# Router logits with the transposed activations as the stationary operand, and an earlier fold in the Fourier stage

## What was changed

The logits are computed for one tile after its transposed copy: the eight 128x128 blocks of `hT` are the stationary operand and the router's weights (36 columns) move, so that the result has one row a token at once, in the same place in PSUM. The buffer `logits_T`, ScalarE's copies and the transposes of the logits are gone. In the Fourier stage VectorE's order becomes combined 0, 1, 2, fold 0, combined 3, 4, fold 1, combined 5, 6, fold 2, combined 7, fold 3 (before: combined 0 to 3, fold 0, combined 4, 5, fold 1, combined 6, 7, fold 2, fold 3).

```diff
             @block.scalar
...
-                    if router is not None and t % 2 == 1 and t > 1:
-                        copy_logits(t // 2 - 1)
-                if router is not None:
-                    copy_logits(T // 2 - 1)
...
             @block.tensor
             def _(pe):
-                def logits(q):
-
+                def logits(t):
                     pe.wait_ge(rl, 32)
-                    pe.wait_ge(ea, 2 * q + 2)
-                    pe.wait_ge(ed, 2 * q + 2)
-                    wait(pe, lc, q - 1)
+                    pe.wait_ge(ea, t + 1)
+                    pe.wait_ge(ed, t + 1)
                     for j in range(KT):
-                        last = nc.tensor.matmul(g.ps[0:LOGITS, 4 + q % 2, 0:2 * P], rw[:, j, :], hT[:, j, 2 * q * P:(2 * q + 2) * P], start=j == 0, stop=j == KT - 1)
-                    last.then_inc(lp, 1)
-
-                def by_token(q):
-                    pe.wait_ge(lc, q + 1)
-                    for t in (2 * q, 2 * q + 1):
-                        last = nc.tensor.transpose(g.ps[:, 6, t * LOGITS:(t + 1) * LOGITS], lt[:, q % 2, (t % 2) * P:(t % 2 + 1) * P], g.ident[0:LOGITS, 0:LOGITS])
-                    last.then_inc(lt_used, 1)
+                        nc.tensor.matmul(g.ps[:, 6, t * LOGITS:(t + 1) * LOGITS], hT[:, j, t * P:(t + 1) * P], rw[:, j, :], start=j == 0, stop=j == KT - 1)
...
                     last.then_inc(tr, 1)
-                    if router is not None and t % 2 == 0 and t > 0:
-                        logits(t // 2 - 1)
-                    if router is not None and t % 2 == 1 and t > 1:
-                        by_token(t // 2 - 1)
+                    if router is not None and t > 0:
+                        logits(t - 1)
                 if router is not None:
-                    logits(T // 2 - 1)
-                    by_token(T // 2 - 1)
+                    logits(T - 1)
...
             V.tensor_copy(keep[:], g.masks[:, M_GT * P:M_GT * P + 1])
             combined(0)
+            combined(1)
             for a in range(4):
                 if a < 3:
-                    combined(a + 1)
+                    combined(2 * a + 2)
                 folded(a)
+                if a < 3:
+                    combined(2 * a + 3)
```

More of the change, by code:

```diff
@@ L154, in norm_transpose @@
         hr, tr = g.sem(f"h_ready_{tag}"), g.sem(f"h_transposed_{tag}")
-        if router is not None:
-            lt = sb("logits_T", [LOGITS, 2, 2 * P])
-            lt_used = g.sem(f"logits_transposed_{tag}")
-            lp, lc = g.sem(f"logits_T_ready_{tag}"), g.sem(f"logits_T_copied_{tag}")
         by_feature = lambda t: g.ps[:, 2 * (t % 2):2 * (t % 2) + 2, :].rearrange("p a (j n) -> p (a j) n", n=P)
@@ L178, in squares @@
                     nc.scalar.activation(junk[:], x[:, t, :], ACT.Square, accum_out=ss[:, t:t + 1]).then_inc(ssr, 1)
[L180 to L183, removed]
                 squares(0)
@@ L2084, in on_vector, with combined @@
             first_row = slice(0, 1)
[L2086 to L2095, removed]
+            def combined(n):
+                t = tiles[n]
+                dve.wait_ge(gt[n % BUF], 16 * (n // BUF + 1))
+                for k in range(2):
+                    ins = V.scalar_tensor_tensor(out=g.x[:, t, :], in0=yg[:, n % BUF, k, :], scalar=g.gates[:, k, t:t + 1], in1=g.x[:, t, :],
+                                                 op0=ALU.mult, op1=ALU.add)
+                    if k == 0:
+                        step(ins)
+                ins.then_inc(ad, 1)
             def folded(a):
```

## The computation

```python
def hier_moe(h, rg_w, rg_b, re_w, re_b, w1, w3, w2):       # 1024 tokens, 1024 features
    x32 = h.reshape(t, d).astype(f32)
    g_prob = jax.nn.softmax(x32 @ rg_w + rg_b, axis=-1)                      # 4 groups
    g_p, g_idx = lax.top_k(g_prob, 1)
    e_logits = jnp.einsum('td,dge->tge', x32, re_w) + re_b                   # 32 experts
    e_prob = jax.nn.softmax(e_logits[jnp.arange(t), g_idx], axis=-1)
    e_p, e_local = lax.top_k(e_prob, 2)
    ...                                                     # gates, two experts a token
    return expert_dispatch(...)

def fourier_mixer(h, w_f):
    f = jnp.fft.fft2(hg, axes=(1, 3), norm='ortho').real    # hg: h in 4 groups of 256 features
    return f.reshape(b, s, d) @ w_f

# layer 0: x += diff_ssd_mixer(rmsnorm(x)); x += hier_moe(rmsnorm(x))
# layer 1: x += fourier_mixer(rmsnorm(x));  x += hier_moe(rmsnorm(x))
```

## Baseline

| | before |
|---|---|
| median of 3 runs | 1733.91 us (1732.31 to 1734.73) |
| profiled execution: time / span | 1734.62 us / 1732.8 us |
| mean granted TensorE clock | 0.933 of full speed |
| busy TensorE / VectorE / ScalarE / GpSimd | 86% / 60% / 45% / 21% |
| transposes and logits, layer 0 | 742.1 to 771.6 us from the span's start |
| Fourier stage up to TensorE's first matmul | 1158.3 to 1181.8 us |
| transposes and logits, layer 1 | 1289.4 to 1319.7 us |

### One profiled run, no edit

How to read it: one execution, slowest core, us unless ns; L and a number is a source line. 1 busy time by engine, 2 the same in 40 slices (tenths; PEclk the granted TensorE clock), 3 DMA queues, 4 the chain that set the end, 5 groups by cost and what they waited for, 6 DMA issues and landing times. The chain is left out here.

```text
span 1732.8 us, 21770 instructions
## 1 busy us (share of the span) xinstructions
PE 1489.6 (86%) x7021; PEld 1137.6 (66%) x7021; DVE 1046.9 (60%) x1535; ACT 777.2 (45%) x1344; POOL 356.7 (21%) x415
## 2 busy tenths in 40 slices
PE   5997994899999769977999999957984699999980
PEld 4786564789999648844777777723662577777760
DVE  4551893467777743155776776639346677777754
ACT  4334862256565652034655655512113255555530
POOL 2000001211111000021333433411010243443330
PEclk9998996999999989998999999976997799999995
DMA  5000003101000032087899999939023599999957
GB/s 196 27 26 1 1 1 96 37 1 37 1 1 1 1 117 94 1 305 279 314 356 368 368 359 365 344 138 377 1 107 136 181 355 364 366 373 365 368 189 296
DMA packets 87686, 316.92 MB, mean 183 GB/s; under 512 B 23180, under 2 KB 41269, under 8 KB 60478
## 3 DMA queue, kind: packets, MB, share of 16 engines
q1 hardware_dynamic: 58527, 211.10, 33.6%
q10 hardware_dynamic: 9792, 71.31, 10.3%
q0 software_dynamic: 19296, 33.60, 5.2%
HBM read 298.12 MB, written 54.53 MB: 204 GB/s over the span
## 5 line engine op out<-in xcount | busy, mean ns | idle before, releaser
L88 DVE TENSOR_TENSOR w_lo_e<-w_raw,w_hi_e 128x2048 fp32r<-128x2048 f32 x128 | 289.9, 2304 | 61.8 <-ACT w_hi_e L1701 61.8
L1664 PE MATMUL ps<-w,hiddenT_e 128*128 128x512 f32 x512 | 234.2, 600 | 8.5 <-DVE hiddenT_e L1759 8.5
L1701 ACT ACTIVATE w_hi_e<-w_raw 128x2048 fp32r<-128x2048 f32 x122 | 228.0, 1928 | 0.0
L1684 PE MATMUL ps<-w_hi_e,xT_hi_e 128*128 128x512 f32 x512 | 206.8, 404 | 0.0
L1684 PE MATMUL ps<-w_hi_e,xT_lo_e 128*128 128x512 f32 x512 | 200.8, 392 | 0.0
L1684 PE MATMUL ps<-w_lo_e,xT_hi_e 128*128 128x512 f32 x512 | 200.1, 391 | 0.0
L1664 PEld LDWEIGHTS ps<-w,hiddenT_e 128*128 128x128 f32 x512 | 98.2, 192 | 108.1 <-issue 103.3
L1609 POOL DMA_INDIRECT y_rows<-y_block_e,scatter_rows x64 | 65.0, 1016 | 346.7 <-DVE y_block_e L1764 312.3
L1712 ACT ACTIVATE y_block_e<-ps 128x512 f32<-128x512 f32 x64 | 38.2, 597 | 213.0 <-PE ps L1664 213.0
L88 DVE TENSOR_TENSOR xT_lo_e<-ps,xT_hi_e 128x512 fp32r<-128x512 f32 x132 | 85.0, 686 | 58.4 <-ACT xT_hi_e L1707 58.4
L898 PE MATMUL ps<-w_qkv_hi,hT_mix_hi 128*128 128x384 f32 x256 | 91.4, 357 | 26.5 <-DVE w_qkv_lo L88 26.5
(11 more groups left out here) (328 smaller groups left out, 2936.6 us busy)
## 6 DMA issues: line engine op xcount, KB each, us to landing
w_raw<-in_expert_w SPq DMA_DIRECT2D x128, 1024.0 KB, 11.4
w<-in_expert_w ACTq DMA_DIRECT2D x60, 1024.0 KB, 10.1
h_rows<-h_ffn SPq DMA_DIRECT2D x16, 512.0 KB, 8.3
y_by_token_mix<-y_rows SPq DMA_DIRECT2D x8, 1024.0 KB, 12.6
w_fourier_dft<-fourier_rows SPq DMA_DIRECT2D x4, 2048.0 KB, 25.1
y_by_token<-y_rows ACTq DMA_DIRECT2D x8, 1024.0 KB, 9.9
w_qkv_raw<-in_w_in SPq DMA_DIRECT2D x12, 512.0 KB, 5.5
w_ssd_raw<-in_w_in SPq DMA_DIRECT2D x5, 1024.0 KB, 5.7
```

What stands on the lines that cost most here:

```text
L88: return e.tensor_tensor(out=out, in0=a, in1=b, op=op)
L1664: last = nc.tensor.matmul(g.ps[:, 5 + half, :], hT[:, j, :], w2s[:, s, j, half * HALF:(half + 1) * HALF], start=j == 0, stop=j == 1)
L1684: last = nc.tensor.matmul(g.ps[:, s, :], a[:, s, j, :], b[s][:, :, j, :], start=j == 0 and n == 0, stop=j == KT - 1 and n == 2)
L1701: nc.scalar.activation(wh[s][:, n, :, :], raw[:, s, n, :, :], ACT.Copy).then_inc(whr, 1)
```

## Forecast, written ahead of the run

TensorE was taken to set the pace in both layers' transposes and logits, and to wait for the fold in the Fourier stage. Savings of 7 us and 1.3 us made 8.3 us, so 1726.3 us, range 1721.5 to 1731.

## On the chip

Change in run time: +1.0%.

| | before | after |
|---|---|---|
| median | 1734.06 us (4 runs, 1732.31 to 1734.73) | 1757.54 us (4 runs: 1758.59, 1758.27, 1756.81, 1740.36) |
| profiled execution: time / span | 1734.62 / 1732.8 us | 1758.27 / 1756.4 us |
| mean granted TensorE clock | 0.933 | 0.909 |
| transposes and logits, layer 0 (first transpose to first routing operation) | 742.14 to 772.60: 30.5 us | 743.04 to 784.70: 41.7 us |
| transposes and logits, layer 1, the same | 1289.41 to 1320.64: 31.2 us | 1302.51 to 1344.16: 41.7 us |

The ratio is 1.0104, interval 1.0072 to 1.0136. One of the four executions took 17 us less than the other three, at a mean clock of 0.916 and not 0.909 or 0.910; the profile with the router's change alone, further down, is of an execution of about that time.

The account below looks back on a forecast made before the run.

Parts of the forecast that it names:

- What bounds the stage: Transposes and logits, both layers: TensorE sets the pace, 7.02 us for two tiles, including a 0.95 us wait for ScalarE's copy.
- the price of a logit instruction: New logits, both layers: 0.119 us each if 36 columns hide behind the load, 1.9 us for a tile's 16.
- 0.2 us a layer for the low clock: Start of transposes and logits: part of the low clock lowers the saving from 3.7 to 3.5 us a layer.
- one way in which the change could lose: New logits: 128x128 loads cost 0.234 us each, 3.7 us a tile, about 1747 us; slower by over 0.2%: chance 0.04.
- 3.5 us a layer: Transposes and logits: saving without copy, wait and second transposes, 7 us in two layers, nearly all reaching the end.
- The fold: Fourier stage: fold can start up to 1.8 us sooner, last fold about 0.8 us later; 1.3 us gain counted.

## Looking back

### Why the prediction was wrong

**What bounds the stage: right.** The prediction said that TensorE sets the pace in the transposes and logits of both layers, and that the copy to `logits_T` and its 0.95 us waits vanish. They did, and the end followed the stage: +11.2 us and +10.4 us there are most of the 23.6 us by which the span grew.

**The step that failed: the price of a logit instruction was taken at 2.4 GHz, with the clock "low" only at the start.** The prediction took 0.119 us from matmuls with one column at the high clock, so 1.9 us for a tile's logits and 6.0 us for a pair of tiles, and took off 0.2 us a layer for the low clock. In the changed kernel an instruction took 0.205 us, a tile's logits 3.28 us, the eight transposes 1.74 us and not 1.1, a pair of tiles 10.0 us. The main cause of the loss is TensorE's clock: it was 0.50 of full speed (1.2 GHz) for all of both stages, though TensorE was busy 40.7 of 41 us. The old logits ran at 1.00, after the first 4 to 6 us of the stage.

**That it is the clock and not the loads is shown by three kernels.** With the 36 columns moved three times over, in the same instructions behind the same loads, the kernel took 1722.9 us and not 1757.5. With four wide matmuls ahead of each stage it took 1720.5 us, and a logit instruction 0.107 us. With no instruction changed, but the first logits one tile later, so that three tiles of transposes and not two come first, it took 1724.9 us. In the first and the last the granted clock rose after 3.5 to 6 us, and in the second it was high from the start. Where the clock rises in time or is high already, the stage takes 23 to 26 us from the first transpose to the last logit, and where it doesn't, 40.7 us.

The Trainium skill, "TensorE: Matmul & The Clock Gate", section "LDWEIGHTS (loading the stationary operand)", puts a load at its columns divided by 1.2 in ns, which is 107 ns for 128 columns. At the high clock the spacing in the trace agrees, 1.71 us for 16 instructions or 0.107 us each; at the low clock it does not, with 0.205 us each.

The same page of the Trainium skill, section "Part 1: The HAM clock gate", says the clock is set by how busy the array has been. Here the busy time of the profile did not tell the clock: 99% busy went with 1.2 GHz in both layers.

**What the prediction had at hand.** It gave one way in which the change could lose: loads at 0.234 us each as at half clock, 3.7 us a tile, and 1747 us. That is the right direction, but it was told as dearer loads in this mix, with a chance of only 0.04 for slower, and the transposes stayed at 1.1 us. The low clock was in the rows of before: the stage began at 0.50 in both layers and left it after 3.5 and 5.8 us of transposes, before the first logits. The old order had three tiles of transposes ahead of the first logits. The change put its narrow instructions behind two, 3.8 us after the start. The question that wasn't asked was what would raise the clock in the new order.

**Where the clock does rise, the gain was under-sized.** The prediction forecast 3.5 us a layer. With the router's change alone, layer 0's stage began at the low clock as before, the clock rose after 4.5 us, and the stage took 23.8 us from the first transpose to the last logit, against 29.5 us before: 5.7 us less. A logit instruction took 0.107 us and not 0.119, and eight transposes 0.96 us and not 1.1. With the first logits one tile later, which lets the clock rise in both layers, the whole kernel took 1724.9 us, 9.0 us less than before. The forecast of 1726.3 us is close to the time of that kernel, not of the changed one.

**The fold: right in its mechanism, too small to be seen in the time.** The prediction counted 1.3 us from a fold that starts when the power is ready. TensorE did start 1.8 us sooner after the stage's begin (21.8 us, before 23.5). With the fold alone changed the kernel took 1732.8 us against 1733.9, a ratio of 0.9996 (0.9985 to 1.0007): no difference that can be told from noise, and 1.3 us is not excluded.

**Still open.** One of four executions of the changed kernel took 1740.4 us, and five of six with the router's change alone took 1739 to 1743 us. One of the latter was profiled and had the high clock in layer 0's stage and not in layer 1's; for the others this is concluded from their times. What decides it from one execution to the next was not settled, nor whether the two kernels really differ in how often.

### What to carry to other kernels

Before pricing a narrower instruction mix on TensorE, read the granted clock at the stage's start and ask what raised it there and whether that still comes first in the new order; a stage that starts at 1.2 GHz can stay there though TensorE is never idle. If a narrow mix must run, keep the clock high by wide work in a wait, or put the wide instructions first: one tile of reordering was worth 33 us against the usual time of the changed kernel, and 15 us against its one faster execution. When untouched instructions slow down along with the new ones, as the transposes did from 1.1 to 1.7 us, look at the clock before the loads.

### What the runs showed of the hardware that I had not expected

- TensorE busy 99% of 41 us stayed at 1.2 GHz, with eight instructions of 128 columns and sixteen of 36 in turn, in both layers.
- More streaming in the same instructions made them faster: with 108 columns behind each load they took 0.111 us each, with 36 columns 0.205 us, the first at 2.4 GHz and the second at 1.2 GHz.
- The mix that didn't raise the clock ran at 1.00 for 22 us once it was high. With 36-column logits alone, without transposes between them, the clock fell after 3.4 us in one layer of the kernel with the later logits, and in the other it lasted through all 5.45 us of them.
- The same program fell in two times 17 to 20 us apart. In the execution that was profiled at the lower one, one stage took 23.8 us with the high clock and the other 40.7 us without it.
